# Opening conditions shared by TensorE and VectorE, masks made in a later stage, fewer loads handed out in short stages, condition sums spread by a transfer

### What does this kernel compute?

```python
def first_block(...):
    silu_c = jax.nn.silu(c)                       # c: (1, 1024)
    for i in range(DEPTH):                        # DEPTH = 2
        mod = silu_c @ ada_w[i] + ada_b[i]        # ada_w[i]: (1024, 6 * 1024)
        sh_t, sc_t, ga_t, sh_c, sc_c, ga_c = jnp.split(mod, N_MOD, axis=-1)
        hn = modulate(rms_norm(x, norm_tm_g[i]), sh_t, sc_t)    # h * (1 + scale) + shift
        # layer 0: rwkv7_mix, layer 1: dilated_attention_mix
        x = x + ga_t[:, None, :] * tm
        hn = modulate(rms_norm(x, norm_cm_g[i]), sh_c, sc_c)
        x = x + ga_c[:, None, :] * hier_moe(hn, ...)
    return rms_norm(x, final_g)
```

### Which lines change?

- Opening: VectorE no longer makes the masks, and runs four of the eight condition units; TensorE runs the other four as matmuls with the condition values as weights, 32 output rows for each of four sums, which a copy and 16 column matmuls (weights of 64 columns, a two-hot pick) bring into columns. ScalarE's square root comes ahead of its late small loads, and some constants move from VectorE to GpSimd.
- The masks are made by VectorE in the first projection stage, after its last condition unit.
- `ahead` takes a limit, and `to_features_phase` hands out at most 7 loads more.
- In both projection stages the sums for the later shift and scale come from two wide matmuls (ones as weights, 32 output rows) each, are copied to SBUF, and a transfer of GpSimd's queue spreads one row over the partitions as columns.

```diff
 
 
-def ahead(k, sp, end):
+def ahead(k, sp, end, most=None):
 
 
     stop = min([s for s in k.stops if s >= end], default=len(k.plan))
     upto = end
     while upto < stop and k.slots[upto][1] < end:
         upto += 1
+    if most is not None:
+        assert k.issued + most >= end
+        upto = min(upto, k.issued + most)
     issue(k, sp, upto)
 
 
...
+def condition_halves(k, pe, acc, bank_):
+
+
+    ones = k.desc[:, PER_GROUP - 1:PER_GROUP].to_broadcast([P, 32])
+    for h in range(2):
+        mm = pe.matmul(k.ps[32 * h:32 * h + 32, bank_, :], ones, acc[:, h * HALF:(h + 1) * HALF], start=True, stop=True,
+                       skip_group_check=True)
+    mm.then_inc(k.ada_made.sem, 1)
+
+
+def halves_to_columns(k, eng, rows, j):
+    for h in range(2):
+        eng.dma_start(k.mod[h * CH:(h + 1) * CH, j, :], rows[32 * h:32 * h + 1, :]).then_inc(k.ada_landed.sem, 16)
+
+
 def condition_out(k, link, vec, i, norm, bank_, m, spans):
 
 
     for n, j in enumerate(spans):
-        src = k.ps[:, bank_, (m + n) * K8:(m + n + 1) * K8]
+        src = k.mod[:, j, :] if bank_ is None else k.ps[:, bank_, (m + n) * K8:(m + n + 1) * K8]
         link(vec.tensor_tensor(k.mod[:, j, :], src, k.ada_cols[:, i, j, :], ADD))
         if j == 3 * norm + 1:
...
+def mixer_masks(k, b, vec, link):
+
+
+
+    rows_int, rows_of, cols_of, same = b.rows_int, b.rows_of, b.cols_of, b.same
+    for j, m in enumerate(b.blocks):
+        k.vec_chain.mark(vec.tensor_scalar(rows_int[:, j:j + 1], b.row_int, CH - m, None, ALU.bitwise_and))
+    link(vec.tensor_copy(cols_of.rearrange("p j n -> p (j n)"), b.cols_int.rearrange("p j n -> p (j n)")))
+    link(vec.tensor_copy(rows_of, rows_int))
+    link(vec.tensor_scalar(b.id2, cols_of[:, 0], rows_of[:, 0:1], None, ALU.is_equal))
+    for z, w, op in ((0, 0, ALU.is_gt), (0, 1, ALU.is_ge), (1, 0, ALU.is_lt), (1, 1, ALU.is_le)):
+        k.vec_chain.mark(vec.tensor_scalar(b.tri[:, z, w], cols_of[:, 0], rows_of[:, 0:1], None, op))
+    vec.wait_ge(k.vec_chain.sem, k.vec_chain.n)
+
+    for z in range(2):
+        side = b.tri[:, 1 - z, 0]
+        for i, m in enumerate(STAGES):
+            inner = same[:, z, i]
+            if m < CH:
+                link(vec.scalar_tensor_tensor(out=same[:, z, i + 1], in0=cols_of[:, b.blocks.index(m)],
+                                              scalar=rows_of[:, b.blocks.index(m):b.blocks.index(m) + 1], in1=side,
+                                              op0=ALU.is_equal, op1=MUL))
+            outer = same[:, z, i + 1] if m < CH else side
+            if i:
+                link(vec.tensor_tensor(b.stage[:, z, i], outer, inner, SUB))
+            else:
+                link(vec.tensor_copy(b.stage[:, z, i], outer))
...
-            pool.sem_inc(k.pool_done.sem, 1)
             link(pool.iota(places, pattern=[[1, PLACES]], base=0, channel_multiplier=0))
             link(pool.tensor_copy(k.places[:, :], places))
+            for half in range(2):
+                at = slice(half * CH, (half + 1) * CH)
+                link(pool.memset(b.blk[at, at], 1.0))
+                link(pool.memset(b.blk[at, (1 - half) * CH:(2 - half) * CH], 0.0))
+            link(pool.memset(b.seg, 1.0))
+            link(pool.memset(b.seg[:, 0:2 * T:CH], 0.0))
 
...
             pe.wait_ge(k.pool_done.sem, k.pool_done.at(1))
             pe.wait_ge(k.norm_ready.sem, k.norm_ready.at(1))
             transposes(k, pe, xn, K8, 0).then_inc(k.pe_done.sem, 1)
-            for m in range(8):
+            for m in range(4):
                 pe.wait_ge(k.ada_read.sem, k.ada_read.at(m + 1))
                 pe.sem_inc(k.used, 1)
-                if m % 4 == 3:
-                    condition_columns(k, pe, accs[m // 4], 4, m // 4)
+            pe.wait_ge(k.act_done.sem, k.act_done.at(1))
+            for m in range(4, 8):
+                landed(k, pe, n0 + m)
+                w = unit(k, n0 + m, D)
+                for kk in range(2):
+                    s = 2 * (m - 4) + kk
+                    for h in range(2):
+                        r = 32 * (2 * kk + h)
+                        mm = pe.matmul(k.ps[r:r + 32, 5, :], k.cond[:, s:s + 1].to_broadcast([P, 32]),
+                                       w[:, kk, h * HALF:(h + 1) * HALF], start=(m == 4), stop=(m == 7),
+                                       skip_group_check=True)
+                mm.then_inc(k.used, 1)
+                if m == 5:
+                    condition_columns(k, pe, accs[0], 4, 0)
+            pe.wait_ge(k.vec_done.sem, k.vec_done.at(3))
+            for s in range(K8):
+                for h in range(2):
+                    mm = pe.matmul(k.ps[h * CH:(h + 1) * CH, 4, K8 + s:K8 + s + 1], accs[1][:, s:HALF:K8], pick[:, h:h + 1],
+                                   start=True, stop=True, skip_group_check=True)
+            mm.then_inc(k.ada_made.sem, 1)
 
         @block.vector
         def _(vec):
...
-            link(vec.memset(b.seg[:, 0:2 * T:CH], 0.0))
...
+            vec.wait_ge(k.pool_done.sem, k.pool_done.at(1))
+            for h in range(2):
+                k.vec_chain.mark(vec.tensor_tensor(pick[:, h:h + 1], k.ident[:, 32 * h:32 * h + 1],
+                                                   k.ident[:, 64 + 32 * h:65 + 32 * h], ADD))
...
-            for m in range(8):
-                condition(k, link, vec, n0 + m, m % 4, accs[m // 4])
-                if m == 6:
+            for m in range(4):
+                condition(k, link, vec, n0 + m, m, accs[0])
+                if m == 3:
...
+            used_up(k, vec, n0 + 8)
+            link(vec.tensor_copy(accs[1][:, 0:HALF], k.ps[:, 5, :]))
+            vec.sem_inc(k.vec_done.sem, 1)
             vec.wait_ge(k.ada_made.sem, k.ada_made.at(2))
             condition_out(k, link, vec, 0, 0, 4, 0, EARLY)
...
             act.activation(k.cond[:, :], k.cond[:, :], ACT.Silu).then_inc(k.act_done.sem, 1)
+            act.wait_ge(k.vec_done.sem, k.vec_done.at(1))
+            act.activation(rms, rms, ACT.Sqrt).then_inc(k.act_done.sem, 1)
             for dst, src in (*columns[3:], *b.early):
                 act.dma_start(dst, src).then_inc(k.early_landed.sem, 16)
-
-            act.wait_ge(k.vec_done.sem, k.vec_done.at(1))
-            act.activation(rms, rms, ACT.Sqrt).then_inc(k.act_done.sem, 1)
             act.wait_ge(k.vec_done.sem, k.vec_done.at(2))
             link(act.activation(k.sin[:, :, :], red, ACT.Sin))
...
     with k.nc.Block() as block:
         @block.sync
         def _(sp):
-            ahead(k, sp, end)
+            ahead(k, sp, end, most=SHORT)
...
+        @block.gpsimd
+        def _(pool):
+            pool.wait_ge(k.ada_moved.sem, k.ada_moved.at(1))
+            for m in range(2):
+                halves_to_columns(k, pool, b.acc[:, m * HALF:(m + 1) * HALF], LATER[m])
...
                     conditions((8, 9))
                     vec.wait_ge(k.ada_made.sem, k.ada_made.at(2))
-                    condition_out(k, link, vec, 0, 1, 0, 0, LATER[:2])
+                    for m in range(2):
+                        mark(vec.tensor_copy(b.acc[0:CH, m * HALF:(m + 1) * HALF], k.ps[0:CH, m, :]))
+                    vec.wait_ge(k.vec_chain.sem, k.vec_chain.n)
                     vec.sem_inc(k.ada_moved.sem, 1)
                     conditions(range(10, 16))
+                    mixer_masks(k, b, vec, link)
+                    vec.wait_ge(k.ada_landed.sem, k.ada_landed.at(64))
+                    condition_out(k, link, vec, 0, 1, None, 0, LATER[:2])
...
                     pe.wait_ge(k.act_done.sem, k.act_done.at(1))
                     for m in range(2):
-                        condition_columns(k, pe, accs[m], 0, m)
+                        condition_halves(k, pe, accs[m], m)
...
         def _(pool):
             pool.iota(diff.bitcast(I32), pattern=[[1, T + P]], base=-P, channel_multiplier=-1).then_inc(k.pool_done.sem, 1)
+            for m in range(2):
+                pool.wait_ge(k.ada_moved.sem, k.ada_moved.at(m + 1))
+                halves_to_columns(k, pool, halves, LATER[m])
...
                 if step < 2:
-                    condition_out(k, link, vec, 1, 1, 0, step, LATER[step:step + 1])
+                    if step:
+                        vec.wait_ge(k.ada_landed.sem, k.ada_landed.at(32))
+                    link(vec.tensor_copy(halves[0:CH, :], k.ps[0:CH, 0, :]))
                 else:
                     link(vec.tensor_copy(k.gate_row[:, step - 2], bank(k, 0 if step == 2 else 4, 2)))
                 vec.sem_inc(k.ada_moved.sem, 1)
+            vec.wait_ge(k.ada_landed.sem, k.ada_landed.at(64))
+            condition_out(k, link, vec, 1, 1, None, 0, LATER[:2])
...
                 if m in COLUMNS:
-                    condition_columns(k, pe, accs[COLUMNS.index(m)], 0, COLUMNS.index(m))
+                    condition_halves(k, pe, accs[COLUMNS.index(m)], 0)
```

More of the change, by code:

```diff
@@ L30 @@
 SCRATCH = 8
+SHORT = 7
 EARLY, LATER = (0, 1), (3, 4, 2, 5)
@@ L214, in make_core @@
     k.tile_done = Signal(sem("tile_done"))
```

(35 more changed lines are left out.)

### What does the profiler show before the change?

One profiled execution on the slowest core, in us unless ns is written; L12 is line 12 of the kernel. 1 busy time (PEld: TensorE's weight loads), 2 busy tenths in 40 slices (PEclk: granted clock), 3 DMA queues, 4 the chain that ended last, 5 costly groups with the idle time before them and its releaser, 6 DMA issues. The chain is left out here.

```text
span 2727.1 us, 35676 instructions
## 1 busy us (share of the span) xinstructions
PE 2429.7 (89%) x15097; PEld 1350.6 (50%) x15097; DVE 906.7 (33%) x1816; ACT 407.7 (15%) x769; POOL 94.4 (3%) x172
## 2 busy tenths in 40 slices
PE   3989997689998999978998999779997999779996
PEld 3758886433336767743333555334332555334332
DVE  7766775431114111522112351222113341221112
ACT  0033332010000000411000132001001132010001
POOL 0000000000000000001000000001000000001000
PEclk7989998789998999979999999879999999879998
DMA  9800001839996654035998334425998434426995
GB/s 363 288 1 3 4 3 42 330 123 421 421 418 223 216 200 170 32 123 202 421 422 357 128 127 140 167 93 240 421 421 327 142 124 147 150 93 255 421 420 228
DMA packets 138642, 601.85 MB, mean 221 GB/s; under 512 B 33576, under 2 KB 36712, under 8 KB 83696
## 3 DMA queue, kind: packets, MB, share of 16 engines
q1 hardware_dynamic: 126480, 591.64, 55.5%
q10 hardware_dynamic: 12000, 7.88, 1.0%
HBM read 598.43 MB, written 1.05 MB: 220 GB/s over the span
## 5 line engine op out<-in xcount | busy, mean ns | idle before, releaser
L2069 PE MATMUL ps<-arena,region 128*64 128x512 f32 x2048 | 453.6, 595 | 5.3 <-POOL region L2212 5.3
L2657 PE MATMUL ps<-arena,x_features 128*128 128x512 f32 x704 | 325.3, 606 | 3.9 <-PEq L638 3.9
L2069 PEld LDWEIGHTS ps<-arena,region 128*64 128x64 f32 x2048 | 141.1, 137 | 272.4 <-issue 265.5
L2099 PE MATMUL ps<-region 128*128 128x512 f32 x512 | 237.0, 605 | 0.0
L337 PE MATMUL ps<-arena,region 128*128 128x512 f32 x480 | 214.1, 607 | 22.9 <-PEq L638 19.8
L2086 PE MATMUL ps<-arena,region 128*64 128x512 f32 x1024 | 230.8, 592 | 2.1 <-DVE region L2187 2.1
L2194 DVE COPY region<-ps 128x512 f32<-128x512 f32 x64 | 44.3, 693 | 554.6 <-PE ps L2086 554.6
L2657 PEld LDWEIGHTS ps<-arena,x_features 128*128 128x128 f32 x704 | 128.6, 193 | 135.7 <-issue 133.5
L367 PE MATMUL ps<-x_features,arena 128*128 128x256 f32 x768 | 170.1, 385 | 2.4 <-PEq L638 2.4
L2099 PEld LDWEIGHTS ps<-region 128*128 128x128 f32 x512 | 91.7, 189 | 144.2 <-issue 144.2
L2136 ACT ACTIVATE region<-ps 128x512 f32<-128x512 f32 x64 | 38.3, 599 | 833.4 <-PE ps L2086 833.4
(11 more groups left out here) (400 smaller groups left out, 2460.2 us busy)
## 6 DMA issues: line engine op xcount, KB each, us to landing
arena<-in_moe_w_gate SPq DMA_DIRECT2D x64, 1024.0 KB, 11.5
arena<-in_moe_w_up SPq DMA_DIRECT2D x64, 1024.0 KB, 13.7
arena<-in_moe_w_down SPq DMA_DIRECT2D x64, 1024.0 KB, 17.0
arena<-in_w_exp_gate SPq DMA_DIRECT2D x64, 1024.0 KB, 11.0
arena<-in_w_exp_up SPq DMA_DIRECT2D x64, 1024.0 KB, 13.1
arena<-in_w_exp_down SPq DMA_DIRECT2D x64, 1024.0 KB, 16.6
arena<-in_ada_w SPq DMA_DIRECT2D x48, 1024.0 KB, 12.1
arena<-in_w_in SPq DMA_DIRECT2D x40, 1024.0 KB, 5.0
```

Source lines behind the costliest of these rows:

```text
L2069: mm = pe.matmul(v3(k.ps[e * CAP:(e + 1) * CAP, 6, :], 2, F), xe[:, q % 2, s, e], w, start=(s == 0), stop=(s == K8 - 1), skip_group_check= ...
L2099: pe.matmul(k.ps[:, 2 * tile + h, :], gatedT[:, q % 2, tile * P:(tile + 1) * P], out[:, h * HALF:(h + 1) * HALF], start=False, stop=True, ...
L2657: mm = pe.matmul(k.ps[:, 2 * (j % 2) + tile, :], x, row[:, 0:HALF], start=(s_ == 0), stop=(s_ == K8 - 1))
```

### How fast was the old version?

| what | value |
|---|---|
| time, median of 3 | 2724.45 us (2724.26 to 2729.02) |
| profiled execution | 2728.82 us, span 2727.1 us |
| PE (TensorE matmul) busy | 2429.7 us, 89% |
| PEld (weight load) busy | 1350.6 us, 50% |
| DVE (VectorE) busy | 906.7 us, 33% |
| ACT (ScalarE) busy | 407.7 us, 15% |
| POOL (GpSimd) busy | 94.4 us, 3% |
| HBM read | 598.43 MB, 220 GB/s over the span |
| mean granted TensorE clock | 0.935 |

### What was predicted before the run?

VectorE was taken to bound the opening, TensorE the projections, and the handing out of loads the stage after the transposes. 9 + 3.3 + 9.3 + 11.5 = 33.1 us, less 2 for late transfers, gave 2693 us, range 2682 to 2707.

### Faster or slower?

New time over old: 0.9886, so faster.

| | before | after |
|---|---|---|
| median of 4 runs | 2724.36 us | 2692.7 us |
| range | 2718.18 to 2729.02 | 2689.26 to 2697.12 |
| ratio to before, 95% interval | | 0.9886 [0.9861, 0.9911] |
| span of the profiled execution | 2727.1 us | 2687.5 us |
| mean granted TensorE clock | 0.935 | 0.946 |

The account below looks back on a forecast made before the run.

Parts of the forecast that it names:

- four terms: Gains in opening, first projection, attention projection and transposes: 9 + 3.3 + 9.3 + 11.5 = 33.1 us.
- the limit on the loads: Transposes ahead of the first output projection: with seven loads the next stage starts at 475 instead of 486.93, 11.5 us.
- the wide sums in the attention projection: Attention projection: two column batches, VectorE idle beside them, cost 4.7 us each with slow matmuls behind; 9.3 us saved.
- the allowance of 2 us: Whole kernel: 2 us taken off the summed gains for transfers that come late.
- First projection stage: TensorE bounds it: wide matmuls save 7 us, VectorE's 9 us of masks and copies give 3.7 back; net 3.3 us.
- What held the start of the opening: Opening: VectorE's masks come first, so squares start only at 11.96; afterwards squares at about 6.5, normalized rows at 11.
- Size of the opening's gain: Opening: VectorE's four units to 22, TensorE's units and column records about 16 us, end near 41; 9 us less.
- What an earlier end of the opening is worth: Opening: its 9 us less entered the sum for the whole kernel in full.
- slow matmuls behind such batches: Both projection stages: matmuls behind column batches run slow; counted within the 7 us and 4.7 us per batch.

### Why was the prediction right in the sum, and which steps were off?

The change made the kernel 31.7 us faster (2724.36 to 2692.7 us), and 2693 was forecast, from four terms. Main cause: two of them, the limit on the loads and the wide sums in the attention projection, make 22 us of the 32. The four terms measured 6.0 + 3.3 + 9.3 + 12.5 = 31.1 us, and 9 + 3.3 + 9.3 + 11.5 less 2 for late transfers, 31.1 us too, were forecast. That these agree is luck: the opening gave 3.0 us less than forecast, the limit 1.0 us more, and the allowance of 2 us made up for the rest. The steps on the opening were in part wrong, and the total hid it.

- **Limit on the loads, forecast 11.5 us.** Right. Before, TensorE stood 13.91 us after the transposes for SyncE, which was handing out loads that the next stage did not need to begin; after, 2.00 us. The stretch went from 66.15 to 53.64 us, 12.5 less, and with the limit alone taken out of the changed kernel it took 66.07 and the whole 2705.94 us. That VectorE now stands 11.38 us for its first condition unit costs nothing: TensorE's 64 records end the stage.
- **Wide sums in the attention projection, forecast 9.3 us.** Right, 9.3 us measured; with the column matmuls back there the stretch took 9.6 us more. Both parts that the forecast named are there: a batch is 1.05 instead of 3.75 us, and the projection's matmuls behind it run at full speed, where around the one-column batches the granted clock over 21 us was 0.92 and 0.84, that is, some of it at 1.2 GHz. The wide records run in strips of 32 weight columns and follow each other in 0.22 us in pairs, where full ones take 0.45 (8 in 3.60 us). This agrees with the Trainium skill, TensorEngine Tiling (Array Packing), Key Properties, by which tiles of the array work in parallel.
- **First projection stage, forecast 3.3 us net: 7 us saved on TensorE, 3.7 us given back to VectorE.** The sizes were right: TensorE came 6.7 us sooner to its sums of squares and then stood 3.31 us for VectorE, which makes the masks between its last condition unit and the squares. But the 3.7 us do not follow from the terms given. VectorE had 7.7 us to spare; 9 us more work against 7 us less of TensorE's would give back 8.3 us and leave no gain. Not named was VectorE's idle time for the column batches, which the wide sums cut from 10.55 to 5.00 us; the squares came only 4.1 us later in the stage. With the masks behind the squares TensorE's wait was gone, the stage took 3.5 us less, and the work after the recurrence began 3.8 us earlier.
- **What held the start of the opening: wrong.** The prediction gave the masks alone, which came first on VectorE. The masks did delay the squares (11.96 against 6.90 us), but the normalized rows then waited for ScalarE's square root at 18.96, behind small loads that ScalarE was handing out until 17.6. With the masks gone and the root still behind the loads, the rows came at 20.22 us instead of 21.14: the masks alone were worth 0.9 us there. The root ahead of the loads brought them to 11.75.
- **Size of the opening's gain, forecast 9 us, measured 6.0.** VectorE's units were sized well (end at 22.03, forecast 22). TensorE's four units and column records were put at 16 us and took 13.0 us (22.39 to 33.3 and 2.09 us from 39.50): the last 32 of the 48 column records, with 64-column weights, came 0.065 us apart, where the first 16 came 0.25 apart. A wait was put at nothing: the root, put ahead of the small loads, puts them 4.9 us later (last one seen at 37.1 instead of 32.2), and VectorE waits for all of them, 15.09 us, to make the angles from just one, ahead of the copy of TensorE's sums. With a wait for the needed loads alone the copy began at 33.48 instead of 38.69, 5.2 us earlier, and the features were written by 39.0 us; the forecast was near 41. So the missed 5.2 us showed as 3.0 only because TensorE's part had been put too high.
- **What an earlier end of the opening is worth: not a term of its own, and taken as one for one.** For the change itself this held: the 6.0 us are all there at the recurrence's start (9.3 = 6.0 + 3.3). It did not hold for the next step. With the wait for unneeded loads gone, the stage ended 3.1 us earlier and not 5.2, since SyncE was handing out its last load until 41.70, and the kernel got slower (24.9 us less than before, not 31.7): ScalarE's handing out of ten loads in the next stage stretched from 23.0 to 39.4 us, and a 2 KB bias at their end held VectorE 12.74 us and TensorE 11.85. With the bias first that wait was gone, and the kernel took 35.6 us less than before, though its trace shows another wait, 4.54 us for a PSUM copy of ScalarE, held by the same handing out. Why the handing out stretches stays open. The DMA engines were busy throughout (a share of 1.02 to 1.14 in slices of 10 us from 40 to 110 us in the changed kernel), but the share was 1.03 and 1.11 too while the ten loads took 14.7 us in the kernel before, and no run changes the other loads alone. That the loads of both engines can stand in each other's way agrees with the Trainium skill, DMA: Bandwidth & Descriptors, Issuing engines are not separate DMA queues, by which transfers started by any engine run on the same 16 DMA engines.

The remaining 7.7 us by which the two profiled executions differ, all in the second block, are most likely no part of the change: its stretch took 1222.2 us without the limit, and between 1219.5 and 1225.4 in five other kernels whose code there is the changed one's.

### What carries over to other kernels?

Where stages end together, look at who is still handing out loads: an engine that only feeds the next stage can hold this one (13.9 us here), and a limit on what it hands out cost nothing here, as the rest went out at once in the next stage. A consumer that waits on one semaphore for many loads waits for the last of them (15.09 us here); before that wait is taken away, look at what the next stage then waits for, since here the kernel first got slower, and hand out first the small loads that are needed soonest. When one engine's first wait is taken away, ask for the next one behind it, as the square root and the masks overlapped here. Before work is moved to an engine that seems idle, find the place where another engine waits for its next result: the same masks cost the stage 3.5 us ahead of the squares, and behind them the trace shows no wait of TensorE for them.

### What did the runs show of the hardware?

- Handing out a load is not of constant cost, and the DMA share does not tell how long it takes. In the changed kernel a small one took ScalarE 0.32 us at a share of 1.05 (19.3 to 20.7 us) and a 512 KB matrix 11.41 us at 1.03 (46.5 to 58 us); the longest took 13.07 us at 1.04. ScalarE's ten loads of the first projection stage took 14.7, 19.8, 24.5, 23.0, 39.4 and (in another order) 50.6 us as the stage began at 51.2, 48.4, 45.5, 45.2, 42.1 and 41.7 us. ScalarE's copies behind them in its program came late for it.
- The granted clock fell around batches of matmuls with one output column, though TensorE was busy throughout by the profile. The prediction counted on slow matmuls behind such batches; the rows of the two batches of the first projection stage before the change (32 records, about 0.24 us apart, from 99.09 to 106.5 us) show that the fall begins inside the second batch. The granted clock is the third number from the end:

```profile
99.00:102.70 3.70, 3.70 (x18) 3.70 (x17) 0.00 (x0) 0.00 (x0) 0.00 (x0) 1.00 1.02 412
102.70:106.50 3.80, 3.80 (x17) 3.80 (x18) 0.00 (x0) 0.00 (x0) 0.00 (x0) 0.55 0.96 395
106.50:110.00 3.50, 3.50 (x10) 2.82 (x11) 3.06 (x5) 0.00 (x0) 0.00 (x0) 0.51 0.42 122
```

- The batches themselves hardly depend on the clock: 16 records took 3.75 us at 1.00 (the first one above) and 3.94 us at 0.50 (from 31.62 us, in the opening before the change).
- With wide records in their place the clock was 1.00 from 93 to 97 us after the change.
- The same wait of TensorE did not always cost the same. Behind 3.31 us for VectorE the sums of squares ran at 1.00 and took 3.67 us in the changed kernel, and at 0.67 and 5.37 us in the one with the square root behind the small loads.
